# Down projection of units five to eight by seven products of half blocks, in a two-layer hybrid trunk

## What was changed

The down projection of units 4 to 7 (the second layer) is done by seven products. The inner dimension is taken in halves of 11 tiles, the 256 columns in halves of 128, and the output tiles in two groups of four, each in halves of two. A group has seven steps of 22 products with 128 columns, 308 products a unit. Four of the seven weight blocks of a group are sums; 24 copies and 24 accumulating transfers of GpSimd's queue make them for both groups (three blocks of up to 512 KB each), at points spread over the up projections of units 1 to 4. Sums of the gated activations are made by VectorE into the matrices that RWKV uses: in units 4, 5 and 7 in four pieces, three within the last groups of the up projection and one behind its last gate multiplication; in unit 6 between the residuals of the next output projection. VectorE adds each step's product to the residual tiles that it belongs to. A step's weights come as two loads of 1024 columns and one of 768. The down weights are laid out anew for all units, in pairs of output tiles with the inner tiles in halves: 24 loads a unit, where 22 were, for units 0 to 3. In the last unit the output tiles 0 to 3 are turned during the second group, and 4 to 7 after the last step.

```diff
+QUADS = ["A11", "A12", "A21", "A22"]
+DN_FAST = [4, 5, 6, 7]
+GATE_AT = {(GROUPS - 2, 3): 0, (GROUPS - 2, 6): 1, (GROUPS - 1, 5): 2}
+DN_CHUNKS = [(0, 5), (5, 9), (9, KF // 2)]
+
...
             else:
                 out.append((l, (g, SUMS.index(kind)), u, name, None))
-        elif name == "dn0":
-            out += [(l, N_IN + KD + NUP + q, u, f"dn{(8 * q + 7) // KF}", q) for q in range(KF)]
+        elif name[:2] == "dn":
+            m, signals = int(name[2:]), sum(down_signals(v) for v in range(u))
+            if m % 2 == 0:
+                for q in range(6):
+                    out.append((l, N_IN + KD + NUP + 3 * m + q, u, f"dn{m + 1}", None if q == 5 else signals + 5 * (m // 2) + q + 1))
+        elif name[:2] == "ds":
+            (g, s), signals = map(int, name[2:].split("_")), sum(down_signals(v) for v in range(u))
+            kind = STEPS7[s]
+            for b in range(DN_BLOCKS):
+                which = (g, SUMS.index(kind), b) if kind[0] == "S" else N_IN + KD + NUP + 12 * g + 3 * QUADS.index(kind) + b
+                out.append((l, which, u, name, None if b == 2 else signals + 14 * g + 2 * s + b + 1))
     return out
...
+        wsumd = nc.dram_tensor("wsumd", (2, 4, DN_BLOCKS, P, 1024), F32, kind="Internal").ap()
...
         ET = wset[:, 5376:5632].rearrange("p (t s) -> p t s", t=2)
         ysq = wset[:, 0:768]
+        dsum = wset[:, 0:4 * KH * P].rearrange("p (j k t) -> p j k t", j=4, k=KH)
 
...
                     source = weights[l, which] if STEPS7[int(name[-1])][0] == "A" else wsum[l, which[0], which[1]]
                 else:
-                    source = weights[l, which]
-                sp.dma_start(slots[:, i % SLOTS, :], source).then_inc(s_slot[i % SLOTS], 16)
+                    source = wsumd[which] if name[:2] == "ds" and STEPS7[int(name[-1])][0] == "S" else weights[l, which]
+                if name == "ds0_1" and u == DN_FAST[0]:
+                    sp.wait_ge(S["wd_third"], 96)
+                cols = dn_cols(name, i)
+                sp.dma_start(slots[:, i % SLOTS, :cols], source[:, :cols]).then_inc(s_slot[i % SLOTS], 16)
                 if i == 1:
...
             pending = [next(sums[l], None) for l in range(DEPTH)]
 
+            def down_block(kind, group, b):
+                n = 1024 if b < 2 else 768
+                if kind[0] == "A":
+                    return weights[1, N_IN + KD + NUP + 12 * group + 3 * QUADS.index(kind) + b][:, :n]
+                return wsumd[group, SUMS.index(kind), b][:, :n]
+
+            def down_sums():
+                points = [i for i, (u, name) in enumerate(BLOCKS) if 0 < u <= NCH and name[:2] == "us" and 10 < i - AT[u, "us0_0"] < 50]
+                at = 0
+
+                def in_time():
+                    nonlocal at
+                    at += 1
+                    return points[(at - 1) * len(points) // 48]
+
+                for kind, first in (("S1", "A21"), ("S3", "A11"), ("S2", "A11"), ("S4", "A12")):
+                    for group in range(2):
+                        for b in range(DN_BLOCKS):
+                            yield in_time()
+                            g.dma_start(down_block(kind, group, b), down_block(first, group, b),
+                                        max_dma_last_dim=4096).then_inc(S["wd_copy"], 16)
+                for kind, more, ready, count, done in (("S1", "A22", "wd_copy", 384, "wd_first"), ("S3", "A21", "wd_copy", 384, "wd_first"),
+                                                       ("S2", "S1", "wd_first", 192, "wd_second"), ("S4", "S2", "wd_second", 96, "wd_third")):
+                    for group in range(2):
+                        for b in range(DN_BLOCKS):
+                            yield in_time()
+                            g.wait_ge(S[ready], count)
+                            g.dma_start(down_block(kind, group, b), down_block(more, group, b), accum_op=ALU.add,
+                                        max_dma_last_dim=4096).then_inc(S[done], 16)
+
+            sums.append(down_sums())
+            pending.append(next(sums[2]))
+
             def sums_until(l, limit):
...
                 if u + 1 < NU:
                     rwkv(u + 1)
+                if 0 < u <= NCH:
+                    sums_until(2, AT[u, f"us{GROUPS - 1}_6"])
                 if u - 1 >= NU - NCH:
...
 
             def down(u):
+                if u in DN_FAST:
+                    yield from down_by_seven(u)
+                    return
                 n = span_of(u, 1)[1]
                 first = span_of(u, 0)[1] - n
-                for q in range(KF):
-                    w = next_slot()
-                    for e in range(KD):
-                        m, k = divmod(KD * q + e, KF)
-                        i = AT[u, f"dn{m}"]
-                        if k == 0:
-                            bank_free(i)
-                        if m == 0:
-                            pe.wait_ge(S["glu"], KF * u + k + 1)
-                        ins = mm(psum[:, i % 2, :n], w[:, e * P:(e + 1) * P], gT[:, k, first:first + n], start=k == 0, stop=k == KF - 1)
-                        if k == KF - 1:
-                            ins.then_inc(S["blk"], 1)
-                        elif e == KD - 1:
-                            ins.then_inc(S["down_k"], 1)
-                        if u == NU - 2 and k == KF - 1 and m == 0:
+                for pair in range(KD // 2):
+                    i = AT[u, f"dn{2 * pair}"]
+                    for half in range(2):
+                        for b in range(DN_BLOCKS):
+                            w, q = next_slot(), 6 * pair + 3 * half + b
+                            for e in range(8 if b < 2 else 6):
+                                t, k = divmod(8 * b + e, KH)
+                                if half == 0 and k == 0:
+                                    bank_free(i + t)
+                                if pair == 0 and t == 0:
+                                    pe.wait_ge(S["glu"], KF * u + KH * half + k + 1)
+                                ins = mm(psum[:, (i + t) % 2, :n], w[:, e * P:(e + 1) * P], gT[:, KH * half + k, first:first + n],
+                                         start=half == 0 and k == 0, stop=half == 1 and k == KH - 1)
+                                if half and k == KH - 1:
+                                    ins.then_inc(S["blk"], 1)
+                                elif e == (7 if b < 2 else 5):
+                                    ins.then_inc(S["down_k"], 1)
+                                if u == NU - 2 and half and k == KH - 1 and 2 * pair + t == 0:
+                                    ln_mean(2 * u + 2)
+                                if u == NU - 2 and half and k == KH - 1 and 2 * pair + t == 3:
+                                    ln_var(2 * u + 2)
+                            yield
+
+            def down_by_seven(u):
+
+                first = span_of(u, 0)[1] - 2 * P
+                old = [gT[:, k, first:first + P] for k in range(KF)]
+                new = [gT[:, k, first + P:first + 2 * P] for k in range(KF)]
+                t1, t3, t2, t4 = ([dsum[:, j, k, :] for k in range(KH)] for j in range(4))
+                moving = [old[:KH], t1, t2, new[KH:], t3, old[KH:], t4]
+                for g in range(2):
+                    base = AT[u, f"ds{g}_0"]
+                    for s in range(7):
+                        bank_free(base + s)
+                        if g == 0 and s == 0:
+                            pe.wait_ge(S["glu"], KF * u + KH)
+                        if g == 0 and s in (1, 2):
+                            pe.wait_ge(S["dsum"], 10 * DN_FAST.index(u) + (1 if s == 1 else 10))
+                        dst = bank((base + s) % 2)[:, 0:2 * P]
+                        for b in range(DN_BLOCKS):
+                            w = next_slot()
+                            for e in range(8 if b < 2 else 6):
+                                t, k = divmod(8 * b + e, KH)
+                                ins = mm(dst[:, t * P:(t + 1) * P], w[:, e * P:(e + 1) * P], moving[s][k],
+                                         start=s in (0, 1, 5) and t == 0 and k == 0, stop=k == KH - 1, skip_group_check=True)
+                            ins.then_inc(S["down_k" if b < 2 else "blk"], 1)
+                        if u == NU - 2 and (g, s) == (0, 1):
                             ln_mean(2 * u + 2)
-                        if u == NU - 2 and k == KF - 1 and m == 3:
+                        if u == NU - 2 and (g, s) == (1, 0):
                             ln_var(2 * u + 2)
-                    if u == NU - 1 and q - 1 in DOWN_ENDS:
-                        to_tokens(u, DOWN_ENDS[q - 1])
-                    yield
+                        if u == NU - 1 and g == 1 and s < 4:
+                            to_tokens(u, s)
+                        yield
                 if u == NU - 1:
-                    to_tokens(u, KD - 1)
+                    for m in range(4, KD):
+                        to_tokens(u, m)
 
             def to_tokens(u, m):
 
```

(122 more changed lines are left out.)

## The program it belongs to

```python
def conv_glu_ffn(h, w_up, conv_w, w_down):
    z = causal_dwconv(h @ w_up, conv_w)
    u, gate = jnp.split(z, 2, axis=-1)
    return (jax.nn.silu(gate) * u) @ w_down
...
    for i in range(DEPTH):
        proj = h @ w_in[i]
        ...
        mix = jnp.concatenate([y_conv, y_swa, y_ret, y_rwkv], axis=-1) @ w_out[i]
        h = layer_norm(ALPHA * h + mix, ln1_g[i], ln1_b[i])
        h = layer_norm(ALPHA * h + conv_glu_ffn(h, ffn_w_up[i], ffn_conv_w[i], ffn_w_down[i]), ln2_g[i], ln2_b[i])
    return h[:, N_META:]
```

## Where the time went without the edit

| measure | value |
|---|---|
| median of three runs | 3098.58 us (3095.91 to 3098.67) |
| profiled execution, its own time | 3098.9 us |
| its span in the profile | 3097.1 us |
| TensorE matmuls busy | 3064.0 us (99%) |
| TensorE weight loads busy | 2748.1 us (89%) |
| VectorE busy | 1460.1 us (47%) |
| ScalarE busy | 923.2 us (30%) |
| GpSimd busy | 154.7 us (5%) |
| TensorE share of the chain that ended last | 96% |
| weight loads by the SyncE queue, share of 16 DMA engines | 54.5% |
| transfers of GpSimd's queue, share of 16 DMA engines | 12.7% |
| HBM read and written | 640.53 MB and 96.47 MB |

### Profiler output for the unedited kernel

One profiled execution on the slowest core, in us unless ns is written; L12 is line 12 of the kernel. 1 busy time (PEld: TensorE's weight loads), 2 busy tenths in 40 slices (PEclk: granted clock), 3 DMA queues, 4 the chain that ended last, 5 costly groups with the idle time before them and its releaser, 6 DMA issues.

```text
span 3097.1 us, 60150 instructions
## 1 busy us (share of the span) xinstructions
PE 3064.0 (99%) x25404; PEld 2748.1 (89%) x25404; DVE 1460.1 (47%) x3528; ACT 923.2 (30%) x2334; POOL 154.7 (5%) x223
## 2 busy tenths in 40 slices
PE   8999999999999999999999999999999999999998
PEld 7788788889998899888998899988999889998997
DVE  4345552356624466154652545616365154652651
ACT  3323440224502243032341324304242042421320
POOL 0111010010001100011000110000000000000000
PEclk9999999999999999999999999999999999999999
DMA  7576466786667967678665896744567445674883
GB/s 251 168 207 207 123 208 213 215 247 218 219 224 232 263 205 253 199 235 256 219 214 188 239 255 206 259 153 153 177 211 260 154 151 188 216 244 166 278 284 114
DMA packets 196218, 656.10 MB, mean 212 GB/s; under 512 B 21344, under 2 KB 40928, under 8 KB 195696
## 3 DMA queue, kind: packets, MB, share of 16 engines
q1 hardware_dynamic: 169456, 555.78, 54.5%
q0 software_dynamic: 26496, 96.48, 12.7%
HBM read 640.53 MB, written 96.47 MB: 238 GB/s over the span
## 4 chain that ended last, share of the span: by engine, by line
PE 96%; DVE 2%; ACT 2%; issue 0%; DMA 0%; SPq 0%; POOL 0%; ACTq 0%; DVEq 0%
PE psum L1099 35%; PE psum L1623 30%; PE psum L1641 20%; PE psum L1093 2%; PE psum L1115 1%; PE psum L1375 1%; PE psum L1387 1%; PE psum L1400 1%; PE psum L1326 1%; PE psum L1448 1%; PE psum L1557 1%; PE psum L1540 0%; PE psum L1495 0%; PE psum L1509 0%; ACT prpt L958 0%
## 5 line engine op out<-in xcount | busy, mean ns | idle before, releaser
L1099 PE MATMUL psum<-hT,slots 128*128 128x256 f32 (+1 forms) x3904 | 887.3, 386 | 2.1 <-ACT hT L707 2.1
L1099 PEld LDWEIGHTS psum<-hT,slots 128*128 128x128 f32 x3904 | 737.7, 190 | 126.6 <-issue 5.5
L1641 PE MATMUL psum<-gT,slots 128*128 128x256 f32 (+1 forms) x2816 | 616.0, 381 | 0.0
L1623 PE MATMUL psum<-tsum,slots 128*128 128x128 f32 (+1 forms) x4928 | 607.4, 277 | 8.4 <-ACT raw L1013 4.9
L1641 PEld LDWEIGHTS psum<-gT,slots 128*128 128x128 f32 x2816 | 533.3, 190 | 77.2
L1623 PEld LDWEIGHTS psum<-tsum,slots 128*128 128x128 f32 x4928 | 573.1, 191 | 24.4 <-issue 20.3
L1623 PE MATMUL psum<-hT,slots 128*128 128x128 f32 (+1 forms) x3696 | 451.3, 275 | 0.0
L1623 PEld LDWEIGHTS psum<-hT,slots 128*128 128x128 f32 x3696 | 431.5, 192 | 1.7
L1746 DVE SCALAR_TENSOR_TENSOR hT<-hT,psum 128x256 f32<-128x256 f32 (+2 forms) x128 | 54.1, 423 | 564.9 <-PE psum L1641 459.6
L1099 PE MATMUL psum<-mixT,slots 128*128 128x256 f32 (+2 forms) x1024 | 226.4, 381 | 1.1 <-DVE hT L1746 1.1
L1099 PEld LDWEIGHTS psum<-mixT,slots 128*128 128x128 f32 x1024 | 194.4, 190 | 29.8 <-issue 1.5
(11 more groups left out here) (281 smaller groups left out, 2759.7 us busy)
## 6 DMA issues: line engine op xcount, KB each, us to landing
slots<-in_weights SPq DMA_DIRECT2D x715, 512.0 KB, 4.2
slots<-wsum SPq DMA_DIRECT2D x308, 512.0 KB, 4.3
wsum<-in_weights POOLq DMA_DIRECT2D x132, 512.0 KB, 5.7
wsum<-wsum POOLq DMA_DIRECT2D x44, 512.0 KB, 7.9
hT<-in_x SPq DMA_DIRECT2D x8, 512.0 KB, 6.7
out<-prpt POOLq DMA_DIRECT2D x8, 512.0 KB, 5.4
tab<-in_tables SPq DMA_DIRECT2D x6, 512.0 KB, 5.8
raw<-rows SPq DMA_DIRECT2D x24, 128.0 KB, 3.1
```

The costliest lines, as they stand in the source:

```text
L1099: ins = mm(psum[:, i % 2, :n], lhsT, rhs, start=k == 0, stop=k == len(pairs) - 1)
L1623: ins = mm(dst[:, e * n:(e + 1) * n], w[:, (4 * e + k) * P:(4 * e + k + 1) * P], moving[s][k], start=s in (0, 1, 5) and e == 0 and k == 0, ...
L1641: ins = mm(psum[:, i % 2, :n], w[:, e * P:(e + 1) * P], gT[:, k, first:first + n], start=k == 0, stop=k == KF - 1)
```

## Timing with the edit

Change in run time: -0.59%.

The changed kernel takes 3078.85 us, the median of four runs (3078.39 to 3080.94), against 3097.64 us for four runs of the kernel before. The ratio is 0.9941, with a 95% interval from 0.9927 to 0.9955: 18.8 us less, where 13.6 were forecast. The profiled executions have spans of 3077.5 and 3097.1 us.

The account below looks back on a forecast made before the run. TensorE, busy for 99% of the span, was taken to bound the kernel nearly everywhere. 3098.6 - 28.7 (products) + 10 (transfers) + 2.5 (gate sums) + 3 (tail) = 3085 us, between 3067 and 3106.

Parts of the forecast that it names:

- The gain: Down projections of four units: 616 records at 111.7 ns, 68.8 us instead of 75.98, saving 7.2 us each, 28.7 in all.
- The sum transfers: Up projections of the second to fifth unit: 12 new weight-sum transfers each cost 2.5 us of TensorE waiting, 10 together.
- the way to the other side: Sums starve weight loads; TensorE loses about 9 us in each of four up projections, ending at 3111 us; no separate chance.
- The price of 1.5 us of DMA time for one: One sum transfer costs about 1.5 us of all DMA engines, from five old ones raising a down stage's share 0.48 to 0.59.
- The wait for the gate sums: Down projection's third product needs all gate sums, ready at about 10.5 us against 9.8 covered: 2.5 us over three units.
- The tail: After the last product four output tiles are turned instead of one; six more transposes with statistics add about 3 us.
- The faster loads of the down projection: Three blocks in 4.9 us match the rate of the last up projection and should fit; no time added.

## Looking back

### Why the prediction was right

The main cause of the measured outcome: in each of four units 352 records of 216 ns on TensorE, 75.97 us, gave way to 616 of 112 ns, 68.8 us by that rate and 69.65 to 70.68 us as measured, on the engine that sets the pace without a gap. With the seven-product form kept in the last unit alone, the other three down projections took 75.97, 75.97 and 76.84 us again, and the kernel took 3098.08 us beside 3096.77 before: all of the gain was gone (what the last unit still won, 5.6 us, was lost in the burst of transfers told below).

- *The gain, forecast as 28.7 us from the rate of the up projection's 128-column products.* Right. Steps of 44 records begin 4.91 us apart, 111.6 ns a record. The four down projections shortened by 5.4, 6.3, 7.2 and 7.0 us, 25.9 in all; the rest is the wait for gate sums below and some 0.6 us at the end of the fifth unit's, where the next loads came late. The form has one eighth fewer multiplications but wins only a tenth, since a record of half the columns took 111.7 ns and not 108.

- *The sum transfers, forecast as 2.5 us of waiting in each of four up projections, 10 in all.* This is the term that was mis-sized, in amount and in kind. In the second, third and fifth unit they cost nothing (181.28 us after beside 181.29 before, 176.38 beside 176.40, 176.46 beside 176.48). In the fourth they cost 5.8 us (6.7 in a second trace of the same kernel), since GpSimd, which waits 74 us for the second group of its RWKV work before it comes to them, sent seven and then five at once. With only the points of these twelve moved later the stage fell from 190.70 to 184.57 us and the kernel from 3080.73 to 3073.47 us; with no transfers at all it took 3072.77. The forecast spread the transfers evenly and took a mean DMA share, some 0.94, as the cause; it did not ask what GpSimd waits for ahead of them. Spaced, the same twelve brought the share to 0.95, and TensorE was still busy for 96.72 of 97 us. Here the danger named as the way to the other side, loads starved by the sums, did occur, but in one unit and for 5.8 us rather than in four for 9 each. The price of 1.5 us of DMA time for one was a mean of two kinds, since the five old transfers that it came from are four copies and one accumulating one. By the share of GpSimd's queue a copy takes about 1.3 us (third unit: 10.1% of 176 us after, 1.4% before, for twelve copies) and an accumulating transfer 2.5 us (burst: 42.4% of 70 us for twelve) to 2.8 us (spaced: 34.3% of 97 us).

- *The wait for the gate sums, forecast as 2.5 us in three units.* Right: the third step began 0.8, 0.75 and 0.75 us late, 2.3 us together. In the seventh unit, whose sums are made during another projection, there was no such wait.

- *The tail, forecast as 3 us.* 1.4 us: the eight statistics took 1.69 us where two had taken 0.51, but the transposes of the first two late tiles ran while VectorE added the last residual.

- *The faster loads of the down projection, said to fit.* Right: DMA share 0.85 in the sixth unit's, with TensorE busy for 68.92 of 69.5 us.

The forecast came out 6 us too slow, 3085 for 3078.85. Its terms add up to 13.2 us saved, and the two traces differ by 19.6, which is 6.4 more: 4.2 from the transfers, 1.6 from the tail, and 2.1 from a part ahead of the change, 1.7 of them by the granted clock, which was 0.93 and 0.89 at 10 to 30 us before and 1.00 after. Against it stand 1.2 us in the eighth unit's up projection, which the forecast had no term for and whose cause stays open, and 0.3 us in the down projections (25.9 us won, with the gate sums taken off 26.2 forecast). So about a third of the distance is scatter between executions and tells nothing of the forecast.

### What to carry to other kernels

Price a cheaper form of a product by what the same form takes elsewhere in the same trace: the whole gain here could be read off one row of another stage. Work that an engine issues "at a point" is issued when that engine gets there: look for the waits that stand ahead of it in its program, because a backlog comes out as a burst, and a buffer that is deep enough for the mean is empty in a burst. Compare the landing time of a load with the time that the other buffers last; that, and not the mean DMA share, told the stage that waited (8.8 us against 7.1) from those that did not (5.6 to 5.9, at a share of 0.95).

### What the runs showed of the hardware that was not expected

An accumulating transfer between HBM tensors took about twice the DMA time of a copy of the same size: 2.5 to 2.8 us against 1.3, worked out above from the share of GpSimd's queue. Fuller engines did not move more, as the profile counts bytes: from 1530 to 1600 us, with the burst, the two large queues took 96% of the engines' time and 280 GB/s were moved, where the eighth unit's up projection moved 298 GB/s at a share of 0.87. GpSimd issued seven accumulating transfers within 5.9 us and then none for 25 us, although at least one more was due from the start of that time and all five before its end; what held it stays open.
